# Attention with fused bias, scaling and maximum, and another order of transposes and scores on TensorE

**Trace summary.** The page is one execution under the profiler, slowest core; times in us unless marked ns, Lnnn a source line. Parts: engine busy times, 40 slices in busy tenths (PEclk is TensorE's granted clock), DMA queues, the critical chain, the costliest instruction groups (busy, mean ns, idle before and its releaser), DMA issues.

```text
span 2438.0 us, 52021 instructions
## 1 busy us (share of the span) xinstructions
PE 2183.0 (90%) x22734; PEld 1377.3 (56%) x22734; DVE 1593.0 (65%) x2501; ACT 1094.9 (45%) x1400; POOL 84.1 (3%) x94
## 2 busy tenths in 40 slices
PE   4999988787999999998999989787879999999894
PEld 2566678655555555554566678755554454444442
DVE  4656545577365454547647445586469999988796
ACT  3333422346242222223333412365347888877683
POOL 0000000000000000000000000000010111100001
PEclk8999989889999999998999879888879999999897
DMA  7210000151144344211220000000079999998895
GB/s 312 79 59 31 17 30 4 50 226 75 70 173 161 134 198 183 81 59 35 79 70 19 14 33 4 34 41 1 1 290 402 407 409 404 406 402 347 329 374 212
DMA packets 58290, 381.23 MB, mean 156 GB/s; under 512 B 7280, under 2 KB 8432, under 8 KB 16592
## 3 DMA queue, kind: packets, MB, share of 16 engines
q1 hardware_dynamic: 46704, 321.01, 33.5%
q0 software_dynamic: 11360, 56.89, 6.1%
HBM read 362.41 MB, written 15.47 MB: 155 GB/s over the span
## 4 chain that ended last, share of the span: by engine, by line
PE 77%; DVE 13%; ACT 5%; DVEq 2%; DMA 2%; issue 1%; ACTq 0%; SPq 0%; POOL 0%; PEldq 0%
PE ps L147 11%; PE ps L148 11%; PE ps L149 11%; PE ps L2001 7%; PE ps L1975 5%; PE ps L1977 5%; PE ps L1976 5%; PE ps L324 2%; PE ps L1277 2%; PE ps L1273 2%; PE ps L1261 1%; DVE att L1594 1%; DMA ring<-in_wmod 1%; PE ps L1530 1%; DVE work L261 1%
## 5 line engine op out<-in xcount | busy, mean ns | idle before, releaser
L147 PE MATMUL ps<-scan,work 128*128 128x512 f16 (+1 forms) x1024 | 287.8, 305 | 31.6 <-DVE work L261 21.1
L148 PE MATMUL ps<-scan,work 128*128 128x512 f16 (+1 forms) x1024 | 289.9, 304 | 0.0
L149 PE MATMUL ps<-scan,work 128*128 128x512 f16 (+1 forms) x1024 | 285.0, 304 | 0.0
L1959 DVE SCALAR_TENSOR_TENSOR work<-ring,work 128x2048 f16<-128x2048 f32 x68 | 154.2, 2288 | 21.3 <-ACT work L1955 21.3
L1682 DVE SCALAR_TENSOR_TENSOR xT<-ps,mod,xT 128x128 f32<-128x128 f32 x208 | 102.2, 544 | 94.3 <-PE ps L149 94.3
L1959 DVE SCALAR_TENSOR_TENSOR scan<-ring,scan 128x2048 f16<-128x2048 f32 x68 | 155.5, 2288 | 8.3 <-ACT scan L1955 8.3
L147 PEld LDWEIGHTS ps<-scan,work 128*128 128x128 f16 x1024 | 101.5, 99 | 100.1 <-issue 40.9
L147 PE MATMUL ps<-pj,scan 128*128 128x128 f16 (+1 forms) x544 | 151.0, 301 | 7.5 <-DVE pj L505 5.1
L1959 DVE SCALAR_TENSOR_TENSOR pj<-hT,pj 128x2048 f16<-128x2048 f32 x68 | 152.6, 2286 | 6.4 <-ACT pj L1955 6.4
L148 PE MATMUL ps<-pj,scan 128*128 128x128 f16 (+1 forms) x544 | 154.3, 301 | 0.0
L261 DVE SCALAR_TENSOR_TENSOR work<-ring,work 128x2048 f16<-128x2048 f32 x52 | 118.5, 2287 | 48.4 <-ACT work L254 48.0
(11 more groups left out here) (417 smaller groups left out, 5086.5 us busy)
## 6 DMA issues: line engine op xcount, KB each, us to landing
ring<-in_e SPq DMA_DIRECT2D x136, 1024.0 KB, 8.2
hT<-in_e SPq DMA_DIRECT2D x68, 1024.0 KB, 8.1
ring<-in_d SPq DMA_DIRECT2D x33, 1024.0 KB, 6.4
ring<-in_win SPq DMA_DIRECT2D x24, 1024.0 KB, 4.9
ring<-in_wmod SPq DMA_DIRECT2D x20, 1024.0 KB, 9.5
pj<-in_wmod POOLq DMA_DIRECT2D x12, 1024.0 KB, 7.5
hT<-in_wmod POOLq DMA_DIRECT2D x12, 1024.0 KB, 15.8
yslots<-pj POOLq DMA_DIRECT2D x17, 512.0 KB, 8.4
```

The source lines that it names most:

```text
L147: nc.tensor.matmul(out, w[0], x[0], start=start, stop=False)
L148: nc.tensor.matmul(out, w[0], x[1], start=False, stop=False)
L149: return nc.tensor.matmul(out, w[1], x[0], start=False, stop=stop)
L1959: nc.vector.scalar_tensor_tensor(msplit(n)[1], mring(n), W_SCALE, msplit(n)[0], ALU.mult, ALU.subtract).then_inc(S["m_used"], 1)
```

**Old kernel.**

- time, median of 3: 2439.9 us
- the profiled execution, its own time: 2440.2 us
- its span in the trace: 2438.0 us
- busy: TensorE, VectorE, ScalarE: 2183.0, 1593.0, 1094.9 us
- stretch 1555 to 1690 us (layer 1's attention and its edges): TensorE, VectorE, ScalarE: 102.79, 104.91, 82.64 of 135 us
- granted clock of TensorE in that stretch: 0.87
- logits of two heads, local, 128x1024 in all (VectorE L1581): 1216 ns
- logits of two heads, cached keys, 128x512 in all (VectorE L1585): 681 ns
- maximum over 128x1536 (VectorE L1594): 1753 ns
- reciprocal, broadcast to 128x128 (VectorE L1609): 952 ns
- exponential of 768 columns (ScalarE L1627): 936 ns
- copy of 768 transposed columns (ScalarE L1636): 792 ns

**Computes.**

```python
# B: window mask, and a sink as one more logit
l_loc = where(mask, einsum('bkgqd,bksd->bkgqs', qi, ki) * scale, NEG_INF)
l_ctx = einsum('bkgqd,bkpd->bkgqp', qi, ck) * scale
p = softmax(concatenate([l_loc, l_ctx, sk], -1))
o = einsum(p[..., :span], vi) + einsum(p[..., span:-1], cv)
# C: relative bias and column mask on the local keys
l_loc = einsum('bhqd,bhrkd->bhqrk', qr, kr) * scale + bias
l_loc = where(col_mask, l_loc, NEG_INF)
l_ctx = einsum('bhqd,bhpd->bhqp', qr, ck) * scale
p = softmax(concatenate([l_loc, l_ctx], -1))
```

**Change tried.** The table of biases is multiplied by 8 (the square root of 64) when the mask is added, so that `tensor_tensor_reduce` can add it to the raw scores, scale the sum by 1/8 and take the row maximum in one operation per head; the cached keys' part is scaled, with its maximum, by `tensor_scalar`, also per head. A small reduction joins and negates the two maxima. A head's local and cached scores now lie side by side in PSUM. The reciprocal is taken of two columns, and broadcast by the operand of the matmul. The transposed columns of each pair's first head are copied by ScalarE, those of the second by VectorE, with a semaphore each. In `attn_pe`, the second head's transposes are issued ahead of the next pair's scores, where they followed them.

```diff
@@ -172,7 +172,7 @@
             spread_ready spread_free_v spread_free_a conv_sq conv_sum conv_r ssq_out rstd_ready
             prod_ready prod_free_v prod_free_a hn_sq hn_sum hn_r w_high h_high h_low proj_done
             conv_ready conv_exp gate_exp rope_ready rope_out sc_ready lg_ready p_ready pt_ready
-            pt_copied pv_ready lg_read r_ready rb_ready o_free mixer_a_done mixer_d_done rpb_loaded out_ready out_free f_ready
+            pt_even pt_odd pv_ready lg_read r_ready rb_ready o_free mixer_a_done mixer_d_done rpb_loaded out_ready out_free f_ready
             f_free f_exp hid_ready out_stored states_out new_kv cache_in attn_done gdn_cols gdn_cols_in gdn_cols_ex gdn_mm gdn_el gdn_cp front_ln rope_free decay_scanned gla_exp gla_front gla_pf
             gla_masked gla_copied gla_pm gla_state""".split()
         S = {n: sem(n) for n in names}
@@ -1450,7 +1450,8 @@
             if i == 0:
                 dve.wait_ge(S["rpb_loaded"], 16 * (l + 1))
             part = rpb.rearrange("p h m c -> p (h m) c")[:, 8 * i:8 * i + 8, :]
-            nc.vector.tensor_tensor(part, part, nmask[:, 1, :].unsqueeze(1).to_broadcast([P, 8, L]), ALU.add)
+            nc.vector.scalar_tensor_tensor(part, part, L ** 0.5, nmask[:, 1, :].unsqueeze(1).to_broadcast([P, 8, L]),
+                                           ALU.mult, ALU.add)
 
         def gdn_all_dve(dve, l):
             cols_end_dve(dve, l)
@@ -1498,10 +1499,15 @@
             return scr[:, (u % 4) * 768:(u % 4) * 768 + 768]
 
         def att_rec(i):
-            return scr[:, 3072 + P * (i % 2):3072 + P * (i % 2) + P].rearrange("p (u c) -> p u c", u=2)
+            return scr[:, 3072 + 2 * (i % 2):3074 + 2 * (i % 2)]
 
         def att_row(i):
             return scr[:, 3328 + P * (i % 2):3328 + P * (i % 2) + P]
+
+        def score(p, x):
+
+            at = 1024 * p + 512
+            return ps[:, at - x["nl"]:at], ps[:, at:at + PAST]
 
         def pv_bank(i):
             return bank(6 + i % 2)
@@ -1511,21 +1517,23 @@
             if i:
                 pe.wait_ge(S["lg_read"], l * NPR + i)
             if l == 0 and i in LATE_AT:
-                mod_ring_pe(pe, base_late + MGROUP * (LATE_AT[i] - 2), bank(2)[:, 256:512])
+                mod_ring_pe(pe, base_late + MGROUP * (LATE_AT[i] - 2), bank(1)[:, 256:512])
             at, kv = slice(x["t"] * P, x["t"] * P + P), slice(x["loc"][0] * P, (x["loc"][-1] + 1) * P)
             for p, h in enumerate(HALVES):
-                mm = nc.tensor.matmul(bank(p)[:, 0:x["nl"]], pj[h, x["q"], at], pj[h, x["k"], kv], start=True, stop=True)
+                mm = nc.tensor.matmul(score(p, x)[0], pj[h, x["q"], at], pj[h, x["k"], kv], start=True, stop=True)
             if x["ctx"]:
                 for p, h in enumerate(HALVES):
-                    mm = nc.tensor.matmul(bank(2 + p)[:, 0:PAST], pj[h, x["q"], at], ck[h, x["c"], :], start=True, stop=True)
+                    mm = nc.tensor.matmul(score(p, x)[1], pj[h, x["q"], at], ck[h, x["c"], :], start=True, stop=True)
             mm.then_inc(S["sc_ready"], 1)
 
         def probs_pe(pe, l, u):
             if not 0 <= u < NU:
                 return
             pe.wait_ge(S["p_ready"], l * NU + u + 1)
-            if u:
-                pe.wait_ge(S["pt_copied"], l * NU + u)
+            if u % 2:
+                pe.wait_ge(S["pt_even"], l * NPR + u // 2 + 1)
+            elif u:
+                pe.wait_ge(S["pt_odd"], l * NPR + u // 2)
             for j in range(PAIRS[u // 2]["n"] // P):
                 mm = nc.tensor.transpose(ps[:, 4 * 512 + j * P:4 * 512 + (j + 1) * P], lbuf(u)[:, j * P:(j + 1) * P], ident[:, :])
             mm.then_inc(S["pt_ready"], 1)
@@ -1534,7 +1542,8 @@
             if not 0 <= i < NPR:
                 return
             x = PAIRS[i]
-            pe.wait_ge(S["pt_copied"], l * NU + 2 * i + 2)
+            pe.wait_ge(S["pt_even"], l * NPR + i + 1)
+            pe.wait_ge(S["pt_odd"], l * NPR + i + 1)
             if i >= 2:
                 pe.wait_ge(S["o_free"], l * NPR + i - 1)
             n = x["n"] // P
@@ -1546,7 +1555,7 @@
                                      start=(j == 0), stop=(j == n - 1))
             pe.wait_ge(S["r_ready"], l * NPR + i + 1)
             for p, h in enumerate(HALVES):
-                mm = nc.tensor.matmul(pv_bank(i)[h, 256:256 + P], att_rec(i)[:, p, :], ident[:, :], start=True, stop=True)
+                mm = nc.tensor.matmul(pv_bank(i)[h, 256:256 + P], att_rec(i)[:, p:p + 1].to_broadcast([P, L]), ident[:, :], start=True, stop=True)
             mm.then_inc(S["pv_ready"], 1)
 
         def attn_pe(pe, l):
@@ -1555,45 +1564,58 @@
                 pe.wait_ge(S["c_padded"], 2)
             pair_scores_pe(pe, l, 0)
             for i in range(NPR + 2):
+                probs_pe(pe, l, 2 * i - 1)
                 if i + 1 < NPR:
                     pair_scores_pe(pe, l, i + 1)
-                probs_pe(pe, l, 2 * i - 1)
                 pv_pe(pe, l, i - 2)
                 probs_pe(pe, l, 2 * i)
             meet("pe", pe)
 
         def logits_dve(dve, l, i):
+
             x = PAIRS[i]
             dve.wait_ge(S["sc_ready"], l * NPR + i + 1)
             lg, nl, n, a = lpair(i), x["nl"], x["n"], 4 * (i % 2)
             if i >= 2:
                 dve.wait_ge(S["pt_ready"], l * NU + 2 * i - 2)
-            sc = ps[:, 0:1024].rearrange("p (u c) -> p u c", u=2)[:, :, 0:nl]
-            if x["t"] == 0:
-                ins = nc.vector.tensor_scalar(lg[:, :, 0:nl], sc, L ** -0.5, None, ALU.mult)
-            elif x["kind"] == "B":
-                m0 = (x["loc"][0] - x["t"] + 1) * P
-                nc.vector.scalar_tensor_tensor(lg[:, :, 0:nl], sc, L ** -0.5,
-                                               swamask[:, m0:m0 + nl].unsqueeze(1).to_broadcast([P, 2, nl]), ALU.mult, ALU.add)
-            else:
-                m0, h = 7 - 2 * (x["t"] - 1), x["heads"][0]
-                bias = rpb[:, h:h + 2, m0:m0 + 8, :].rearrange("p h m c -> p h (m c)")
-                nc.vector.scalar_tensor_tensor(lg[:, :, 0:nl], sc, L ** -0.5, bias, ALU.mult, ALU.add)
+            most = scr[:, 3080 + 4 * (i % 2):3084 + 4 * (i % 2)].rearrange("p (u c) -> p u c", u=2)
+            for p in range(2):
+                loc, past = score(p, x)
+                c = C_SINK + x["heads"][p]
+                sink = par[:, l, c:c + 1]
+                if x["t"] == 0:
+                    ins = nc.vector.tensor_scalar(lg[:, p, 0:nl], loc, L ** -0.5, sink if x["kind"] == "B" else None,
+                                                  ALU.mult, ALU.max, accum_out=att[:, a + p:a + p + 1])
+                else:
+                    if x["kind"] == "B":
+                        m0 = (x["loc"][0] - x["t"] + 1) * P
+                        bias = swamask[:, m0:m0 + nl]
+                    else:
+                        m0, h = 7 - 2 * (x["t"] - 1), x["heads"][p]
+                        bias = rpb[:, h, m0:m0 + 8, :].rearrange("p m c -> p (m c)")
+                    nc.vector.tensor_tensor_reduce(lg[:, p, 0:nl], loc, bias, L ** -0.5, sink if x["kind"] == "B" else NEG,
+                                                   ALU.add, ALU.max, most[:, p, 0:1])
+                    ins = nc.vector.tensor_scalar(lg[:, p, nl:n], past, L ** -0.5, None, ALU.mult, ALU.max,
+                                                  accum_out=most[:, p, 1:2])
             if l == 0 and i in LATE_AT:
-                nc.vector.tensor_copy(mrow(0, LATE_AT[i]), bank(2)[:, 256:512]).then_inc(S["mod_row"], 1)
-            if x["ctx"]:
-                ins = nc.vector.tensor_scalar(lg[:, :, nl:n], ps[:, 1024:2048].rearrange("p (u c) -> p u c", u=2)[:, :, 0:PAST],
-                                              L ** -0.5, None, ALU.mult)
-            ins.then_inc(S["lg_read"], 1)
-            w = n
+                ins = nc.vector.tensor_copy(mrow(0, LATE_AT[i]), bank(1)[:, 256:512])
+                ins.then_inc(S["mod_row"], 1)
             if x["kind"] == "B":
                 c = C_SINK + x["heads"][0]
                 nc.vector.tensor_copy(lg[:, :, n:n + 1], par[:, l, c:c + 3:2].unsqueeze(2))
-                w = n + 1
-            dve.drain()
-            nc.vector.tensor_reduce(att[:, a:a + 2], lg[:, :, 0:w], AX.X, ALU.max)
-            dve.drain()
-            nc.vector.tensor_scalar(att[:, a + 2:a + 4], att[:, a:a + 2], -1.0, None, ALU.mult).then_inc(S["lg_ready"], 1)
+            dve.drain().then_inc(S["lg_read"], 1)
+            if x["t"] == 0:
+                nc.vector.tensor_scalar(att[:, a + 2:a + 4], att[:, a:a + 2], -1.0, None, ALU.mult).then_inc(S["lg_ready"], 1)
+            else:
+                nc.vector.tensor_reduce(att[:, a + 2:a + 4], most, AX.X, ALU.max, negate=True).then_inc(S["lg_ready"], 1)
+
+        def copy_dve(dve, l, i):
+
+            n = PAIRS[i]["n"]
+            dve.wait_ge(S["pt_ready"], l * NU + 2 * i + 2)
+            if i >= 2:
+                dve.wait_ge(S["pv_ready"], l * NPR + i - 1)
```

(22 more changed lines are left out.)

**Forecast.** VectorE and TensorE were both taken as nearly full in attention, with TensorE's order deciding after the change. Longer pairs, less replaced waits, gave some 8 us per layer, 16 in all: 2456 us, range 2441 to 2472.

**Outcome.** The edit cost 1.1% of the run time.

The changed kernel takes 2467.74 us, the median of 4 runs (2464.23 to 2471.12), beside 2440.8 us of the kernel before on the same chip (4 runs, the three named above among them, 2439.2 to 2441.97). The ratio is 1.0107, with a 95% interval of 1.0095 to 1.0120: slower by 1.1%.

What follows compares the result with a forecast made beforehand.

Steps and rivals of the forecast that it cites:

- The way it named: Attention of both layers: odd transposes directly follow even ones and wait for ScalarE's copy of shared PSUM columns, every pair.
- the 0.3 us per large pair: Attention, large C pairs: all TensorE can give, its unbroken work taking 4.57 us against VectorE's 4.85 us step.
- VectorE stops being the limit: Attention: VectorE's work falls below its former 4.85 us per large pair, so TensorE's order decides.
- The estimate of 3.7 to 4 us per large pair: VectorE's work in attention after losing the maximum and most of the reciprocal and gaining the odd head's copy; before, 4.85.
- the wait costs 0.80 us and about 0.15 of hand-over in each large pair: TensorE in attention: odd transposes wait for ScalarE's copy of the even ones, formerly hidden under the next scores.
- The sum of 8 us per layer: Attention's forecast growth per layer, from longer pairs, with TensorE's present copy waits (6.3 us in layer 1) replaced, not added to.
- TensorE's new 5.5 us: Estimated period of a large C pair in attention: 4.57 us of TensorE work plus 0.95 of wait, instead of 4.85.
- the 85 that the prediction names: Time of each layer's attention before the change, read as about 85 us in the trace.
- two layers being alike but for the modulation rows: Both layers' attention was taken to grow alike, some 8 us each; only layer 0 has modulation rows.
- the 16 us forecast: Growth of the whole kernel: some 8 us in the attention of each of two layers.
- VectorE's copy as a cost in busy time alone: Copy of the odd head moved to VectorE in attention: about 0.95 us more VectorE work per pair.

**Why the prediction was right, and where its terms were off.**

The prediction was 2456 us, in a range of 2441 to 2472, and the kernel took 2467.74. The way it named is the way the time went.

The main cause, shown: in the new order of TensorE nothing stands between the even head's transposes and the odd head's, so TensorE waits in every pair for ScalarE's copy of the PSUM columns that both heads use. The trace has 20 such waits per layer, 16.2 us in each, where layer 1 had 6.3. Moving that one call in the otherwise unchanged kernel of before made it 2462.79 us, against 2443.46 for the kernel before run beside it (ratio 1.0076, 1.0050 to 1.0103), and attention then took 215.0 us in both layers together, as much as in the changed kernel (214.5; 196.0 before). Putting the older pair's product between the two heads' transposes in the changed kernel brought it to 2433.25 us (ratio 0.9943), with 2.4 us of such waits per layer; the two extra SBUF buffers that this needed did nothing by themselves (2462.14 us).

That TensorE had little to give was right; the 0.3 us per large pair were about twice what it had. The eight middle pairs of layer 1 took 4.61 us each before, and 4.43 and 4.46 in the two kernels that were freed of the waits (the one with the product between the transposes, and the one with the order of before and both copies on ScalarE). From one C pair's scores to the next C pair's it stayed at 4.57 and 4.56 us there, beside the 4.57 that was read from the trace of before. Their attention stages were 2 to 8 us shorter than before, and the kernels 0.6 and 0.4% faster.

That VectorE stops being the limit was right for this order: its busy time in layer 1's attention fell from 77.79 to 56.85 us, and after the first pair it is not on the chain of waits. The estimate of 3.7 to 4 us per large pair was close: two logits of 689 ns, two cached parts of 420, the copy of 958, the small reduction (157), the reciprocal (165) and the product with the divisor (282) make 3.78 us, to which come four accumulator reads of 83 ns that partly overlap.

That the wait costs 0.80 us and about 0.15 of hand-over in each large pair was right. The trace shows 0.98 us for 768 columns and 0.87 for 640, and 5.47 us from C scores to C scores where 5.5 was forecast.

The sum of 8 us per layer came out in layer 1 (7.86 us, of which 7.1 are the net of the waits), in part by luck. The prediction set TensorE's new 5.5 us against 4.85 us, VectorE's step from one C pair's logits to the next. But VectorE's work for a B pair was shorter, 4.37 us, from this row of the kernel before to the C pair's logits at 1645.56 us:

```profile
1641.19 0.94 DVE L1576 SCALAR_TENSOR_TENSOR work<-ps,swamask 128x768 f32<-128x768 f32 x1
```

The mean of 4.37 and 4.85 is the 4.61 us that a middle pair took, and TensorE's step from C to C was 4.57. So a C pair grew by 0.90 us and not by 0.65. The eight middle pairs grew by 6.3 us together, and the other twelve pairs, eight of which were also counted as large, by only 1.6. The stages took 105.0 and 91.0 us before, and not the 85 that the prediction names, but its sum does not use this.

In layer 0 the sum was too small (10.65 us). The term that was mis-sized is "two layers being alike but for the modulation rows": those were counted as unchanged, and they took 2.7 us more, 18.39 in place of 15.70, the first two of the four pieces at a lower granted clock: 0.74 in place of 0.83 from 492 to 520 us, and 0.50 in place of 1.00 from 519.5 to 522.0.

Behind the second attention the profiled execution shows 5.7 us more than before (762.2 against 756.5 us) that no term held. The same matmuls kept TensorE busy there for 675.4 us in place of 668.1, and by the clock records of the traces it was at its lower level, 1.2 GHz, for 127.2 us of that part in place of 113.6. The other five kernels with changed attention bear this out: this part took 756.7 us with 113.2 at the lower level, 757.2 with 116.7, 757.7 with 117.1, 759.7 with 124.2, and 762.3 with 127.2. So its length goes with the clock and not with the waits: the kernel with 762.3 us is one of the two that were faster than before. Why the clock differs there is not shown. These two, 2.7 and 5.7 us, are as much as lies between the 16 us forecast and the 24.4 in the trace.

The prediction named VectorE's copy as a cost in busy time alone. With the order of before put back in the changed kernel, it still took 2450.36 us (ratio 1.0030, 1.0018 to 1.0043), and attention 210.3 us in both layers, beside 214.5 in the changed kernel and 196.0 before: VectorE's copy then waits for transposes that follow the scores, and the next logits follow that copy, a loop of 5.3 us per large pair. With the copy back on ScalarE as well, the kernel took 2434.24 us, and attention 188.7. So each of the two holds a pair up by itself: the new order makes a middle pair take 5.4 us, and VectorE's copy in the old order 5.3, where it was 4.6 before. Had the prediction walked round that loop, it would have seen that undoing the order gives back only part, 4.2 us of attention's 18.5.

The Trainium skill says on the page "Perfetto Trace Analysis", section "Matmuls", that independent matmul groups should go through different PSUM banks, so that one's evacuation overlaps the next one's matmuls. The trace agrees as far as the cost goes: two groups in the same columns cost 0.98 us for 768 columns each time they stood back to back, and 2.4 us in a whole layer, in place of 16.2, where the older pair's product stood between them. The same page of the Trainium skill, section "Optimization Strategy", says that a gap which repeats on the engine that should be full can mean too few buffers in SBUF or PSUM. In this case more SBUF buffers alone left the waits at 16.2 us; more room in PSUM was not tried.

**What to carry to other kernels.**

When two engines are nearly full, freeing one is worth only the little that the other has to give, and an order that takes a cover away from a copy can cost more than that: look at what stands between two writes to the same PSUM columns. When a copy moves to another engine, walk round the loop that it closes there, for what stands behind it in that engine's order waits as well. Here the cheapest gain was to place work that was ready between the two uses of the columns, and with two more buffers it made a slower change a faster one.

**What the runs showed of the hardware.**

The fused logits with bias, scaling and row maximum took 689 ns for 128x512 from PSUM, where a plain scaling of the same size took 681. Two of them, one for each head, took 1378 ns, where one operation with the bias and without the maximum took 1216 for both heads; the separate maximum over both, with the cached keys, had cost 1753. The read-out of the maximum stands as a row of its own of 83 ns, partly under the next operation.

TensorE's granted clock was 1.00 from 550 to 580 us of the changed kernel, where its matmuls were busy for 25.31 of 30 us, with a wait of up to 1 us in each pair. It was 0.74 from 492 to 520 us, where they were busy for 21.44 of 28 us behind a wait of 7.1 us. In the kernel before it was 0.83 in that stretch, with 22.00 us of busy time behind the same wait. Behind the second attention 13.6 us more at the lower level (127.2 and 113.6) went with 7.3 us more of TensorE's busy time for the same matmuls (675.4 and 668.1).
